# Mixer: output powers behind the states, kernel products of the next batch at the end of TensorE's batch, input rows reversed, Toeplitz source ordered by tau, a rearranged front

## The edit

In the loop of the batches TensorE's order becomes: inject, transposes of x, u and z, swapped states, input weights, state outputs, direct outputs, and then the kernel products of the next batch, which now write the banks 4 and 5, so that the second half of `inject` waits for their copy (`k_copied`). VectorE makes the output powers of the next batch behind the states (their first product ahead of them) and the rotation tables after that, before `z_rest`. ScalarE copies the kernel of the next batch at the end of its batch. GpSimd makes both input powers of a batch in one go, after the rotation table (`t_set`). The rows of a chunk are reversed (`xg`, `F1`, `F2`), so that P1 and P2 are read without reversed copies PR1 and PR2; the source and the target of the Toeplitz DMAs are ordered by tau, then group and channel. In the front the DMAs of the vectors and of lambda move from ScalarE's queue to SyncE's, `Dg` is made behind the angles, the powers P go first into FP and then into F, `dd` stands before the output powers, and VectorE makes one entry of TB that GpSimd made. The tiles of the mixer are laid out anew.

```diff
-        TT = s5("TT", [P, 2, BG, P])
...
+        TT = s5("TT", [P, 2, T, BG, GC], 0)
...
-        Kp = KD[0:GC].rearrange("p (g c) -> p g c", g=BG)
...
+        Kp = KD[0:GC].rearrange("p (t g c) -> p t g c", g=BG, c=GC)
...
-            at_j = (powers[:, :, b * BG:(b + 1) * BG].rearrange("p j g -> p g j").unsqueeze(3)
+            at_j = (powers[:, 1:T, b * BG:(b + 1) * BG].rearrange("p j g -> p g j").unsqueeze(3)
                     .broadcast_to([P, BG, T - 1, GC]))
-            return V.tensor_tensor(o[:, :, 0:T - 1], at_j, over, ALU.mult)
+            return V.tensor_tensor(o[:, :, 1:T], at_j, over, ALU.mult)
...
                 sp.wait_ge(k_copied, b + 1)
                 for i in range(T):
-                    sp.dma_start(TT[i * GC:(i + 1) * GC, b % 2],
-                                 Kp[:, :, (T - 1 - i) * GC:(T - 1 - i) * GC + P]).then_inc(tt_in[b % 2], 16)
+                    sp.dma_start(TT[i * GC:(i + 1) * GC, b % 2], Kp[:, i:i + T]).then_inc(tt_in[b % 2], 16)
...
             for q in range(1, 4):
                 load_x2(q)
             load_xb(1)
...
+                sp.dma_start(vstage[r0:r0 + src.shape[0], t], src).then_inc(s_vec, 16)
+            sp.dma_start(lam, inp["attn_lambda"][0].rearrange("a b -> (a b)").unsqueeze(0)
+                         .broadcast_to([P, 4 * HD])).then_inc(lam_in, 16)
             for i in range(2):
                 load_unit(sp, i, cols(glu_w[0], (i % 2) * D), i)
-            load_xb(2)
-            toeplitz(0)
-            for b in range(1, CT):
-                toeplitz(b)
+            for b in range(CT):
                 if b + 2 < CT:
                     load_xb(b + 2)
+                toeplitz(b)
...
             def kernel_products(b):
 
                 pe.wait_ge(e_set, b + 1)
-                if b >= 2:
-                    pe.wait_ge(z_lo, b - 1)
-                elif b == 0:
+                pe.wait_ge(u_set, b + 1)
+                if b == 0:
                     pe.wait_ge(dd_set, 1)
-                    pe.wait_ge(pv_set, 1)
                 for h in range(2):
                     for g in range(4 * h, 4 * h + 4):
-                        nc.tensor.matmul(ps[0:GC, h, (g % 4) * P:(g % 4 + 1) * P], Bst[:, b * BG + g],
+                        nc.tensor.matmul(ps[0:GC, 4 + h, (g % 4) * P:(g % 4 + 1) * P], Bst[:, b * BG + g],
                                          E[:, b % 2, g, 0:T], start=g % 4 == 0, stop=False)
-                    mm = nc.tensor.matmul(ps[0:GC, h, :].rearrange("p (g c) -> p g c", g=4)[:, :, 0:GC],
+                    mm = nc.tensor.matmul(ps[0:GC, 4 + h, :].rearrange("p (g c) -> p g c", g=4)[:, :, 0:GC],
                                           ident[32:32 + GC, 32:32 + GC],
...
                 for sw in range(2):
+                    if sw:
+                        pe.wait_ge(k_copied, b + 1)
...
                 pe.wait_ge(tt_in[b % 2], (b // 2 + 1) * T * 16)
                 for g in range(BG):
-                    mm = nc.tensor.matmul(y_at(g), U[:, b % 2, g], TT[:, b % 2, g], start=False, stop=g % 4 == 3)
+                    mm = nc.tensor.matmul(y_at(g), U[:, b % 2, g], TT[:, b % 2, :, g], start=False, stop=g % 4 == 3)
                 mm.then_inc(y_ps, 1)
 
             def z_transposes(b):
                 pe.wait_ge(gelu_set, b + 1)
-                pe.wait_ge(k_copied, min(b + 2, CT))
                 if b:
                     pe.wait_ge(z_lo, b)
+                else:
+                    pe.wait_ge(pv_set, 1)
...
+            kernel_products(0)
             for b in range(CT):
                 inject(b)
                 if b + 1 < CT:
                     x_transposes(b + 1)
-                kernel_products(b)
-                swapped_states(b)
-                if b + 1 < CT:
                     u_transposes(b + 1)
                 if b:
                     z_transposes(b - 1)
-                state_outputs(b)
+                swapped_states(b)
                 if b + 1 < CT:
                     input_weights(b + 1)
+                state_outputs(b)
                 direct_outputs(b)
+                if b + 1 < CT:
+                    kernel_products(b + 1)
...
-            act.dma_start(lam, inp["attn_lambda"][0].rearrange("a b -> (a b)").unsqueeze(0)
-                          .broadcast_to([P, 4 * HD])).then_inc(lam_in, 16)
-            cw = inp["ffn_conv_w"].rearrange("l j (t p) -> (l j t) p", p=P)
-            rows = lambda a: a.rearrange("l (t p) -> (l t) p", p=P)
...
-                act.dma_start(vstage[r0:r0 + src.shape[0], t], src).then_inc(s_vec, 16)
...
                 for j in range(T):
-                    ins = nc.scalar.activation(xg[:, :, j], xb[:, b % 2, j].rearrange("k (g c) -> k g c", g=BG),
+                    ins = nc.scalar.activation(xg[:, :, T - 1 - j], xb[:, b % 2, j].rearrange("k (g c) -> k g c", g=BG),
                                                ACT.Copy, scale=ssq[:, 0, j:j + 1])
                 ins.then_inc(xg_set, 1)
...
-                nc.scalar.activation(F1[:, :, T - 1], Bst[:, b * BG:(b + 1) * BG], ACT.Copy).then_inc(f7_set, 1)
+                nc.scalar.activation(F1[:, :, 0], Bst[:, b * BG:(b + 1) * BG], ACT.Copy).then_inc(f7_set, 1)
...
-            act.wait_ge(powers, 1)
-            for j in range(T - 1):
-                nc.scalar.activation(PR1[:, j], P1[:, T - 1 - j], ACT.Copy)
-                ins = nc.scalar.activation(PR2[:, j], P2[:, T - 1 - j], ACT.Copy)
-            ins.then_inc(pr_set, 1)
...
-                        Kp[:, 4 * h:4 * h + 4, 7 * GC:15 * GC],
-                        ps[0:GC, h, :].rearrange("p (g c) -> p g c", g=4), ACT.Copy)
+                        Kp[:, T - 1:2 * T - 1, 4 * h:4 * h + 4].rearrange("p t g c -> p g t c"),
+                        ps[0:GC, 4 + h, :].rearrange("p (g t c) -> p g t c", g=4, t=T), ACT.Copy)
                 ins.then_inc(k_copied, 1)
...
             turn_out(0)
+            gather(1)
+            kernel_out(0)
             mirror(0)
             for b in range(CT):
                 if b + 1 < CT:
                     turn_out(b + 1)
-                    gather(b + 1)
-                kernel_out(b)
-                if b + 1 < CT:
                     u_out(b + 1)
                 if b:
                     z_round(b - 1)
-                if b in (1, 2):
-                    split_hi(act, b - 1, b - 1, 0)
+                if b + 2 < CT:
+                    gather(b + 2)
                 if b + 1 < CT:
-                    mirror(b + 1)
-                    decay(b + 1)
                     weights_out(b + 1)
                     if b + 2 < CT:
                         unscaled_weights(b + 2)
+                    decay(b + 1)
+                if b in (1, 2):
+                    split_hi(act, b - 1, b - 1, 0)
                 gelu(b)
+                if b + 1 < CT:
+                    mirror(b + 1)
+                    kernel_out(b + 1)
             z_round(CT - 1)
...
             V.memset(P1[:, 0], 1.0)
             V.memset(P2[:, 0], 0.0).then_inc(ones_set, 1)
             V.memset(KD[0:GC], 0.0)
-            dve.wait_ge(s_const, 16)
-            dve.wait_ge(s_gd, 32)
-            V.tensor_tensor(Dg[:, :], ident[0:G, 0:G].unsqueeze(1).broadcast_to([G, GC, G]),
-                            gd[:, 0].unsqueeze(2).broadcast_to([G, GC, G]), ALU.mult)
-            V.tensor_tensor(gd[:, 1], gd[:, 1], gd[:, 0], ALU.mult).then_inc(dg_set, 1)
             dve.wait_ge(pro_ps, 1)
...
             V.tensor_scalar(sm[:, 6], sm[:, 15], -1.0, math.pi / 2, ALU.mult, ALU.add).then_inc(pro_dve_a, 1)
+            dve.wait_ge(s_gd, 32)
+            V.tensor_tensor(Dg[:, :], ident[0:G, 0:G].unsqueeze(1).broadcast_to([G, GC, G]),
+                            gd[:, 0].unsqueeze(2).broadcast_to([G, GC, G]), ALU.mult)
+            V.tensor_tensor(gd[:, 1], gd[:, 1], gd[:, 0], ALU.mult).then_inc(dg_set, 1)
...
-            dve.wait_ge(pr_set, 1)
-            dve.wait_ge(pro_act, 3)
-            V.memset(F2[:, :, T - 1], 0.0)
-            V.memset(R[:, :, :, 0:1], 0.0).then_inc(kp_zero, 1)
-            input_power(V, F1, PR1, Bst, 0)
-            input_power(V, F2, PR2, Bsw, 0).then_inc(f_set, 1)
...
             V.tensor_tensor(FP1[:, :], FP1[:, :], fs[0], ALU.subtract)
             link(V.tensor_tensor(FP2[:, :], FP2[:, :], fs[1], ALU.add))
-
-            def output_powers(b):
+            V.memset(F2[:, :, 0], 0.0)
+            V.memset(R[:, :, :, 0:1], 0.0).then_inc(kp_zero, 1)
+            dve.wait_ge(pro_act, 3)
+            input_power(V, F1, P1, Bst, 0)
+            input_power(V, F2, P2, Bsw, 0).then_inc(f_set, 1)
+            dve.wait_ge(gd_out, 1)
+            V.tensor_tensor(dd, ident[32:32 + GC, 32:32 + GC].unsqueeze(1).broadcast_to([GC, G, GC]),
+                            gdT[32:32 + GC].unsqueeze(2).broadcast_to([GC, G, GC]), ALU.mult).then_inc(dd_set, 1)
...
+            def output_product(b):
 
                 if b >= 2:
...
                     dve.wait_ge(pro_act, 4)
...
```

(129 more changed lines are left out.)

## The computation

```python
hn = rms_norm(h, norm_mix_gain[0])
ab = exp((lr + 1j*li) * dt)                      # 64 groups x 64 states
bu = einsum('blgc,gnc->blgn', hn_groups, f * b)  # 16 channels of a group
s[l] = ab * s[l-1] + bu[l]                       # along the sequence
y = einsum('blgn,gcn->blgc', s, c).real + d_skip * hn
z = gelu(y)
val, gate = split(z @ w_glu + b_glu)
h = h + val * sigmoid(gate)
```

## Where the time went without the edit

| | |
|---|---|
| time, median of 3 runs | 1346.06 us (1344.91 to 1348.18) |
| the profiled execution's own time | 1343.37 us |
| its span in the trace | 1341.6 us |
| busy in the span: TensorE products | 1280.4 us (95%) |
| VectorE | 780.9 us (58%) |
| ScalarE | 564.7 us (42%) |
| GpSimd | 612.9 us (46%) |
| window 0 to 42 us (front): TensorE busy | 21.10 us |
| window 177 to 256 us (GLU and the start of the FFN): TensorE busy | 79.00 us of 79.00 |

### One profiled run, no edit

One profiled execution on the slowest core, in us unless ns is written; L12 is line 12 of the kernel. 1 busy time (PEld: TensorE's weight loads), 2 busy tenths in 40 slices (PEclk: granted clock), 3 DMA queues, 4 the chain that ended last, 5 costly groups with the idle time before them and its releaser, 6 DMA issues.

```text
span 1341.6 us, 26054 instructions
## 1 busy us (share of the span) xinstructions
PE 1280.4 (95%) x10235; PEld 1209.7 (90%) x10235; DVE 780.9 (58%) x988; ACT 564.7 (42%) x944; POOL 612.9 (46%) x356
## 2 busy tenths in 40 slices
PE   5688899999999999999999999989999999999998
PEld 4577789999999999999989898879999999998886
DVE  7788822248888888311245555563388888883002
ACT  6565544433334343222365566642333434342113
POOL 5422337644444444566554434424843444444441
PEclk9799999999999999999999999999999999999999
DMA  8122243323332323333321221212233333322222
GB/s 165 25 49 50 40 103 103 95 64 94 94 94 79 93 78 90 104 97 102 96 64 51 61 64 48 63 32 64 80 95 94 94 94 94 94 90 85 96 94 75
DMA packets 186713, 108.86 MB, mean 81 GB/s; under 512 B 7164, under 2 KB 182029, under 8 KB 186381
## 3 DMA queue, kind: packets, MB, share of 16 engines
q1 hardware_dynamic: 185408, 106.96, 28.8%
q10 hardware_dynamic: 1237, 0.94, 0.3%
HBM read 101.58 MB, written 2.10 MB: 77 GB/s over the span
## 4 chain that ended last, share of the span: by engine, by line
PE 34%; issue 30%; DVE 13%; POOL 12%; ACT 4%; DMA 2%; SPq 2%; DVEq 1%; POOLq 0%; ACTq 0%
PE ps L865 9%; POOL wL L300 9%; PE ps L914 8%; PE ps L801 7%; DVE cv L1718 4%; SPq L572 2%; DVE cv L1724 2%; PE ps L951 2%; PE ps L1021 1%; POOL acc L1940 1%; POOL sqt L1939 1%; PE ps L704 1%; DMA TT<-KD 1%; DVE cg L1731 1%; DVE u L1713 1%
## 5 line engine op out<-in xcount | busy, mean ns | idle before, releaser
L300 POOL TENSOR_TENSOR wL<-raw,wH 128x1024 fp32r<-128x1024 f32 x182 | 445.9, 2462 | 560.4 <-ACT wH L296 558.3
L313 PE MATMUL ps<-hgH,wH 128*128 128x264 f32 (+1 forms) x1408 | 285.5, 284 | 2.3 <-DVE hgL L1681 2.3
L313 PE MATMUL ps<-hgH,wL 128*128 128x264 f32 (+1 forms) x1408 | 285.3, 284 | 0.0
L313 PE MATMUL ps<-hgL,wH 128*128 128x264 f32 (+1 forms) x1408 | 285.0, 284 | 0.0
L296 ACT ACTIVATE wH<-raw 128x1024 fp32r<-128x1024 f32 x182 | 186.4, 1048 | 229.4 <-PE ps L313 80.6
L313 PEld LDWEIGHTS ps<-hgH,wH 128*128 128x128 f32 x1408 | 218.9, 189 | 2.8 <-issue 2.7
L313 PEld LDWEIGHTS ps<-hgL,wH 128*128 128x128 f32 x1408 | 218.4, 189 | 0.0
L313 PEld LDWEIGHTS ps<-hgH,wL 128*128 128x128 f32 x1408 | 217.9, 189 | 0.0
L1336 ACT ACTIVATE cg<-cg 128x528 f32<-128x528 f32 (+1 forms) x44 | 28.2, 640 | 267.9 <-DVE cg L1724 267.9
L1718 DVE TENSOR_SCALAR cv<-u,PV 128x528 f32<-128x528 f32 (+1 forms) x44 | 111.4, 2531 | 0.0
L1724 DVE SCALAR_TENSOR_TENSOR cg<-u,PV,cg 128x528 f32<-128x528 f32 (+1 forms) x88 | 99.1, 1127 | 13.0 <-DVE cv L1718 6.7
(11 more groups left out here) (304 smaller groups left out, 2436.6 us busy)
## 6 DMA issues: line engine op xcount, KB each, us to landing
raw<-ffn_w_up SPq DMA_DIRECT2D x88, 512.0 KB, 3.7
raw<-ffn_w_down SPq DMA_DIRECT2D x38, 512.0 KB, 3.5
raw<-attn_w_qkv SPq DMA_DIRECT2D x24, 512.0 KB, 3.7
raw<-s_w_glu SPq DMA_DIRECT2D x16, 512.0 KB, 3.8
TT<-KD SPq DMA_DIRECT2D x64, 64.0 KB, 2.5
raw<-attn_w_o SPq DMA_DIRECT2D x8, 512.0 KB, 3.9
raw<-ffn_w_down SPq DMA_DIRECT2D x8, 384.0 KB, 3.4
xb<-x SPq DMA_DIRECT2D x8, 256.0 KB
```

Of the source, the lines that this page charges most:

```text
L300: nc.gpsimd.tensor_tensor(wL[:, slot, 0:nk], raw[:, slot % 2, 0:nk], wH[:, slot, 0:nk].bitcast(F32), ALU.subtract).then_inc(w_lo, 1)
L313: mm = nc.tensor.matmul(ps[:, bank + b, 0:tw], w[:, slot, k, :], x[:, kt, t0:t0 + tw], start=first and k == 0 and s0, stop=last and k == n ...
```

## Forecast, written ahead of the run

The prediction took the Toeplitz DMA route to close the mixer's batch period, with TensorE gapless behind the mixer. Batches 6, last batch 3 and front 6 sum to 15 us, giving 1331 us, range 1323 to 1339.

## Timing with the edit

The kernel needs nearly the same time, 0.48% less.

| | before | after |
|---|---|---|
| time, median of 19 runs each | 1347.27 us (1343.45 to 1355.39) | 1340.46 us (1335.37 to 1346.86) |
| ratio after to before | | 0.9952, interval 0.9935 to 0.9969 |
| profiled execution, own time | 1343.37 us | 1340.46 us |
| its span | 1341.6 us | 1338.7 us |
| first scan operation | 49.23 us | 45.67 us |

What follows compares the result with a forecast made beforehand.

Steps and rivals of the forecast that it cites:

- That the DMA route leaves the path: Mixer batches: Toeplitz copy at 1 us into the batch, landing at 9, direct outputs at 11, so the DMA stops closing the period.
- The period of 15.2 us, six to seven batches, 6 us: Mixer batches: TensorE's own work plus short waits give 15.2 us, some 1.0 us less per batch, about 6 us in all.
- The last batch, 3 us: Last mixer batch: inject to direct outputs falls from 13 us to 10 without the DMA wait, gaining 3 us.
- The front, 6 us: Front: shorter DMA queue on ScalarE, no reversed copies and reordered VectorE products bring the first scan about 6 us earlier.
- GpSimd's splits meeting the mixer: Late in the mixer: GpSimd's weight splits may meet VectorE's loop; a warning without a size.
- The strongest slower way, a loop of VectorE, ScalarE and copy near 18 us: Mixer: this loop sets a period near 18 us, 7 batches lose 12 us, time about 1349 us; chance of slower 0.03.
- The gain passing to the end nearly whole: Behind the mixer: TensorE runs without a gap, so what the mixer saves or loses reaches the end nearly whole.

## Afterwards

### Why the prediction was wrong: the new order gains at a full clock, and the clock fell in it

**The main cause.** The change was to gain 15 us and gained 6.8 (from 1347.27 to 1340.46 us). The new TensorE order gains 1.4 us per batch at a full clock: from one `inject`, the products that open a batch, to the next it takes 14.82 us against 16.2. But it leaves TensorE, in a row, with the second half of `inject`, the narrow transposes and a wait for VectorE's scan (0.75 us, in the last two batches 3.1 and 2.2), and behind that its granted clock fell to 0.50, for 3.4 to 6.8 us, in five of the seven batches from the second on, the last among them. In the profiled execution of the kernel before it fell in only one of these seven, the last. A batch with one fall takes 16.5 us, so its gain is zero. With constant products put into those waits alone, the kernel took 1330.12 us instead of 1340.46 (ratio to the kernel before 0.9864 instead of 0.9952). Constant products in the kernel before, in its wait for the DMAs, changed nothing that stands clear of the noise (0.9982, interval 0.9957 to 1.0008, so 5.8 us at most). So the clock took about 10 us from the change. That it falls more under the new order shows in the runs' mean clocks too: 0.983 in the median of 19 runs after the change, 0.987 in that of 19 runs of the kernel before. Which part of that sequence lets it fall was not taken apart: filling the wait was enough to keep it at 1.00 in every batch but the seventh, and two batches with the same work and the same wait did not fall.

The Trainium skill, "TensorE: Matmul & The Clock Gate", section "What's actually happening", says it so: "the default state is throttled, and activity releases the throttle". The traces agree in so far as the third batch had a granted clock of 0.50 behind a stretch in which TensorE was busy for 2.40 of 3.40 us, and 1.00 once the wait was filled. The fourth batch, with 2.41 of 3.40, kept 1.00 unfilled, so the busy time of that stretch alone does not tell when the clock falls.

**That the DMA route leaves the path: right.** The prediction said that the copy of the kernel, the DMA issues and the landing of the Toeplitz matrix no longer close the period. TensorE's waits for those DMAs were 9.1 us in seven batches before and are absent after.

**The period of 15.2 us, six to seven batches, 6 us: the step that failed.** The sum took TensorE's work of every batch at a full clock and put the cost of a falling clock at nothing. At a full clock the period was even shorter than forecast, 14.82 us, but four of the six batches that count here fell and took 16.5 us or more. From the `inject` of the second batch to that of the last the kernel before took 99.86 us (163.97 - 64.11), the kernel after 99.02 (159.33 - 60.31): 0.8 us gained instead of 6.

**The last batch, 3 us: mis-sized for the same reason.** From its `inject` to the direct outputs it took 11.4 us (170.76 - 159.33) instead of the 13.0 of the kernel before, a gain of 1.6 us. Then the direct outputs themselves ran at the lower clock, 3.08 us against 1.96, and of the gain 0.5 us was left at the GLU's first product (14.26 us from `inject`, against 14.75). With the waits filled the batch took 11.5 us, which is the 3 us that were expected.

**The front, 6 us: mis-sized, 3.6.** ScalarE's table load began at 3.55 us instead of 8.41, and VectorE finished the rotation tables at 42.9 us instead of 47.9. But ScalarE was then still in the copy of the next input rows and of the kernel, which the new order puts ahead of the mirror (ScalarE's pass over those tables), and the mirror began at 44.74 us. The first scan came at 45.67 us instead of 49.23. This is read from the two traces; no run took that copy away.

**GpSimd's splits meeting the mixer: named, not priced.** These splits make the low parts of the GLU's weights, two of them late in the mixer; the prediction only warned that they might come in the way. In the seventh batch the scan took 3.30 us instead of 1.26 beside them, TensorE waited 3.12 us for it, and the clock fell behind that wait for 6.8 us. With these two splits held back until the last states were made, and nothing else, the kernel took 1334.16 us (ratio 0.9905), about 6 us less than the change alone. The kernel before had a delay of this kind too: two rotation sums of its seventh batch took 2.66 and 2.51 us, where the same operations took 0.5 us in another batch, and the batch took 18.13 us instead of 16.2.

**The strongest slower way, a loop of VectorE, ScalarE and copy near 18 us: it did not come.** With waits filled and splits held back all batches from the second to the seventh took 14.82 us, and the time was 1324.67 us. That loop is in the chain of waits all the same: behind the fourth batch of the kernel after, which ran at a full clock, the copy began at 106.53 us, the moment at which the mirror ended, while TensorE had come to the next `inject` at 106.43. There the loop ties with TensorE's order, at 14.8 us and not at 18.

**The gain passing to the end nearly whole: not quite, in the two profiled executions.** The prediction has TensorE without a gap behind the mixer. The GLU's first product began 5.1 us earlier (178.72 - 173.59), but the span became only 2.9 us shorter (1341.6 - 1338.7). Behind that product TensorE idled for 16.9 us before and 17.6 after, and its clock fell there once before and twice after, for some 3.4 us each time. The traces of the four kernels with an edit have two or three such falls there, so nothing shows that the change brought the second one. The medians of 19 runs, 6.8 us apart, are the better measure.

**Luck.** With the waits filled the kernel took 1330.12 us, beside the 1331 that were forecast, but not by the terms of the forecast: its front gained 3.5 us instead of 6, its seventh batch took 20.5 us instead of 15.2, and other batches made up for it: they took 14.82 us, and in the kernel before the fourth and the seventh had taken 16.9 and 18.1 us and not 16.2.

### What to carry to other kernels

When a reordering removes a long wait from a TensorE loop, look at what is left side by side: here the granted clock fell behind narrow products, transposes and a short wait in a row, and the dense products behind them paid. So read the granted clock by stretches before and after, and price each batch at both levels. If a wait cannot be removed, constant products into a PSUM bank whose content nobody reads are worth a run, as they held the clock here in all batches but one; and when an engine is moved earlier, see which SBUF-heavy work of GpSimd now runs beside VectorE's longest chain.

### What the runs showed of the hardware that was not expected

- A longer wait did no harm where shorter ones did: the kernel before waited up to 1.8 us per batch for its DMAs, between dense products, and its clock stayed at 1.00 in the batches from the second to the seventh of the profiled execution; the kernel after waited 0.75 us, behind transposes, and its clock fell in three of the five batches with that wait.
- The falls do not come in every batch of equal work: the second to the sixth batch, of 170 to 172 recorded products each, took 14.8, 16.5, 14.8, 16.5 and 16.5 us in one execution. The mean clock of 19 runs of the same kernel lay between 0.978 and 0.987, and the times spread over 11.5 us with it.
- VectorE's operations with SBUF operands alone were held up beside GpSimd's: the scan took 3.30 us beside the second of two splits (5.15 us for the two) and 1.26 us with the splits held back. The Trainium skill, "SBUF — State Buffer", section "SBUF: two separate sides", calls the port pair that the two engines share "an exclusive lock, not a bandwidth split"; the trace agrees: the splits ended at 145.80 us, and the scan, begun at 143.61, ended 1.1 us behind them.
